# The two four-tap depthwise convolutions as matmuls with diagonal weights

### What does this kernel compute?

```python
def causal_dwconv(x, w, b):        # x: (B,S,C), w: (K,C)
    # out[s, c] = sum_k w[k, c] * x[s - (K-1) + k, c] + b[c], zeros before the start
    ...
xbc = silu(causal_dwconv(u_xbc, conv_w, conv_b))        # 1536 channels, 4 taps (ssd)
...
xc = causal_dwconv(u_x, conv_w, conv_b)                 # 1024 channels, 4 taps (lru)
r = sigmoid(einsum("bshi,hij->bshj", xb, wr) + br)      # xb = xc in blocks of 64
i = sigmoid(einsum("bshi,hij->bshj", xb, wi) + bi)
a = exp(-8 * r * softplus(-lam));  bx = sqrt(1 - a*a) * i * xc
h = scan(h * a + bx)
...
up = causal_dwconv(h @ w_ffn_up, ffn_conv_w, ffn_conv_b)  # 6144 channels, 3 taps
```

### What does the change do?

For the two four-tap convolutions, GpSimd multiplies the 128x128 identity with each tap's column of channel weights (four bf16 matrices per chunk and tile). ScalarE evicts the projection once, to bf16, behind the three halo columns; TensorE then accumulates four 128x512 matmuls of the shifted views into a fresh PSUM bank. In the xbc chains ScalarE applies bias and SiLU straight from that bank; in the lru chains it writes it twice with the bias, to f32 and to bf16. The four matrices lie in what was the accumulator (xbc) or in the buffer lm, which is used only later in the chain (lru). The product is of bf16 inputs instead of f32.

```diff
+    def view_bf(t, lo, hi, name):
+        v = Tile(t[:, :].bitcast(BF16)[:, lo:hi], name)
+        v.buf = t.buf
+        return v
+
+    def conv_pe_steps(b, gw, gd, halo, hidx, K, woff):
+        H = K - 1
+        ubf = view_bf(gw, 0, H + T, "ubf")
+        dg = [view_bf(gd, k * 128, (k + 1) * 128, f"dg{k}") for k in range(K)]
+        for k in range(K):
+            TS(dg[k][:], ident[:], cvec[:, woff + k:woff + k + 1], None, ALU.mult, None, [ident, cvec], [gd], eng="gpsimd")
+        CP(ubf[:, 0:H], halo[:, hidx, :], [halo], [gw], eng="gpsimd")
+        ACT(ubf[:, H:H + T], b[:], AF.Copy, [b], [gw])
+        banks.put([b])
+        CP(halo[:, hidx, :], ubf[:, T:T + H], [gw], [halo], eng="gpsimd")
+        yield
+        (bc_,) = yield from banks.get(1)
+        P.mm(bc_[:], [(dg[k][:], ubf[:, k:k + T]) for k in range(K)], R=[gd, gw], W=[bc_])
+        yield
+        return bc_
...
-        w, acc = yield from gens.get(2)
+        gw, gd = yield from gens.get(2)
...
-        yield from conv_steps(b, w, acc, halo_s, ch, 4, O_CWS + ch * 4, O_CBS + ch, AF.Silu, dst, dt_)
-        gens.put([w, acc])
+        bc_ = yield from conv_pe_steps(b, gw, gd, halo_s, ch, 4, O_CWS + ch * 4)
+        ACT(dst, bc_[:], AF.Silu, [bc_, cvec], dt_, bias=cvec[:, O_CBS + ch:O_CBS + ch + 1])
+        banks.put([bc_])
+        gens.put([gw, gd])
...
-        yield from conv_steps(b, w, xcf, halo_l, ch, 4, O_CWL + ch * 4, O_CBL + ch, None)
-        xcb = Tile(w[:, 0:T // 2].bitcast(BF16), "xcb")
-        xcb.buf = w.buf
-        ACT(xcb[:], xcf[:, 0:T], AF.Copy, [xcf], [xcb])
+        bc_ = yield from conv_pe_steps(b, w, lm, halo_l, ch, 4, O_CWL + ch * 4)
+        xcb = view_bf(w, 516, 516 + T, "xcb")
+        ACT(xcf[:, 0:T], bc_[:], AF.Identity, [bc_, cvec], [xcf], bias=cvec[:, O_CBL + ch:O_CBL + ch + 1])
+        ACT(xcb[:], bc_[:], AF.Identity, [bc_, cvec], [w], bias=cvec[:, O_CBL + ch:O_CBL + ch + 1])
+        banks.put([bc_])
```

### What does the profiler show before the change?

One profiled execution on the slowest core, in us unless ns is written; L12 is line 12 of the kernel. 1 busy time (PEld: TensorE's weight loads), 2 busy tenths in 40 slices (PEclk: granted clock), 3 DMA queues, 4 the chain that ended last, 5 costly groups with the idle time before them and its releaser, 6 DMA issues.

```text
span 2937.2 us, 30633 instructions; the slowest of 8 cores (2920.7 to 2937.2 us)
## 1 busy us (share of the span) xinstructions
PE 1687.6 (57%) x8518; PEld 845.9 (29%) x8518; DVE 1422.3 (48%) x1871; ACT 1296.3 (44%) x2266; POOL 715.7 (24%) x1076
## 2 busy tenths in 40 slices
PE   2530335364426647685664768566476855647685
PEld 1210112132313333332333333223333322333332
DVE  2630546456205582472558247245824724582472
ACT  2540464645423452472445247244524724452372
POOL 1111212122001340170134017013401711340171
PEclk9665666676657768898776889877688987768898
DMA  9358319897272102233210223321022332102232
GB/s 184 74 88 93 62 58 130 128 151 107 101 258 72 44 15 86 86 144 138 78 44 15 87 86 142 131 86 43 15 86 86 137 130 93 44 15 86 86 128 88
DMA packets 83720, 273.50 MB, mean 93 GB/s; under 512 B 5984, under 2 KB 52320, under 8 KB 58464
## 3 DMA queue, kind: packets, MB, share of 16 engines
q1 hardware_dynamic: 35712, 232.70, 22.3%
q0 software_dynamic: 47840, 38.83, 12.4%
HBM read 301.96 MB, written 47.19 MB: 119 GB/s over the span
## 4 chain that ended last, share of the span: by engine, by line
PE 30%; DVE 20%; issue 17%; ACT 12%; DMA 11%; POOL 9%; DVEq 1%; another core or an unknown queue 0%; POOLq 0%; ACTq 0%; SPq 0%
PE ps_bank L183 21%; DVE s_gen L316 9%; ACT s_gen L309 7%; PE ps_bank L1049 6%; DMA s_slot<-wscr 4%; DMA wscr<-p_a 3%; POOL s_halo_f L325 3%; DMA wscr<-w_in 3%; POOL s_regA L313 3%; POOL s_gen L325 2%; DVE s_h_tok L316 2%; PE ps_ptr L611 1%; DVE s_gen L707 1%; DVE s_ssm_state L313 1%; DVE s_ybuf L313 1%
## 5 line engine op out<-in xcount | busy, mean ns | idle before, releaser
L183 PE MATMUL ps_bank<-s_hT,s_slot 128*128 128x512 bf16 (+2 forms) x4160 | 904.4, 379 | 267.2 <-DMA s_slot<-wscr 141.8
L316 DVE SCALAR_TENSOR_TENSOR s_gen<-s_gen,s_cvec 128x512 f32<-128x512 f32 x846 | 664.6, 825 | 473.9 <-ACT s_gen L309 448.2
L183 PEld LDWEIGHTS ps_bank<-s_hT,s_slot 128*128 128x128 bf16 x4160 | 398.3, 106 | 759.8 <-issue 415.7
L309 ACT ACTIVATE s_gen<-ps_bank,s_cvec 128x512 f32<-128x512 f32 (+1 forms) x554 | 394.9, 733 | 258.8 <-PE ps_bank L183 258.4
L309 ACT ACTIVATE s_gen<-ps_bank 128x512 f32<-128x512 f32 x346 | 205.5, 594 | 456.8 <-POOL s_gen L325 279.9
L309 ACT ACTIVATE s_gen<-s_gen 128x512 f32<-128x512 f32 (+1 forms) x288 | 178.2, 627 | 116.0 <-DVE s_gen L316 105.4
L611 PE MATMUL ps_ptr<-s_ident,s_h_tok 128*128 128x128 bf16 x392 | 49.5, 306 | 307.3 <-DVE s_h_tok L316 307.3
L309 ACT ACT_TABLE_LOAD x109 | 139.8, 1283 | 192.8 <-PE ps_bank L183 92.7
L1049 PE MATMUL ps_bank<-s_slot,s_regA 128*128 128x512 bf16 x768 | 172.2, 388 | 62.2 <-POOL s_gen L325 46.7
L183 PE MATMUL ps_bank<-s_gen,s_bd 128*128 128x512 bf16 x128 | 62.1, 569 | 250.7 <-ACT s_gen L309 250.6
L183 PE MATMUL ps_bank<-s_ue,s_tri 128*128 128x128 f32 x544 | 115.1, 374 | 90.2 <-POOL s_ue L313 88.7
(11 more groups left out here) (124 smaller groups left out, 2151.1 us busy)
## 6 DMA issues: line engine op xcount, KB each, us to landing
s_slot<-wscr SPq DMA_DIRECT2D x194, 1024.0 KB, 5.0
s_x_tok<-x SPq DMA_DIRECT2D x32, 512.0 KB, 8.3
wscr<-w_up POOLq DMA_DIRECT2D x12, 1024.0 KB, 60.9
wscr<-w_in POOLq DMA_DIRECT2D x9, 1024.0 KB, 46.0
out<-s_x_tok SPq DMA_DIRECT2D x16, 512.0 KB, 2.6
wscr<-w_down POOLq DMA_DIRECT2D x6, 1024.0 KB, 94.5
wscr<-w_in POOLq DMA_DIRECT2D x8, 512.0 KB, 8.7
s_rowb<-rowb SPq DMA_DIRECT2D x1, 2584.0 KB, 12.1
```

Source lines behind the costliest of these rows:

```text
L183: inst = e.matmul(out, l, r, start=(i == 0), stop=(i == n - 1))
L309: return op("scalar", lambda e: e.activation(out=out, in_=in_, func=func, **kw), R, W, dur=0.22 + out.free_size() / 1200.0, aset=ASET.get( ...
L316: return op("vector", lambda e: e.scalar_tensor_tensor(out=out, in0=in0, scalar=scalar, in1=in1, op0=op0, op1=op1), R, W, dur=vdur(out))
```

### How long did it take before?

| | us |
|---|---|
| median of 3 runs | 2941.61 (2934.31 to 2941.72) |
| the profiled execution | 2938.7 |
| its span on the slowest core | 2937.2 |
| PE / VectorE / ScalarE / GpSimd busy | 1687.6 / 1422.3 / 1296.3 / 715.7 |
| granted TensorE clock, mean of that core | 0.764 |

### What happened to the run time?

The edit cost 2.8% of the run time.

The changed kernel takes 3022.2 us (median of 10 runs; before: 2941.3 us, median of 10 on the same chip). The ratio is 1.0275, 95% interval 1.0254 to 1.0296: 2.7% slower, where 2.6% faster was forecast.

The account below looks back on a forecast made before the run. The prediction took VectorE to bound both the xbc and the lru and SSD stretches. From 2942 us it added 15 (xbc) and took off 94 (lru: 46 prefix, 48 full tiles), about 2865 us, range 2780 to 2955.

Parts of the forecast that it names:

- The step that failed first: GpSimd: four 128x128 products a chunk at an estimated 0.45 us each, between 0.29 us and 1.34 us rows.
- just under: xbc stretch: GpSimd, at 4 x 0.45 us plus two halo copies, 2.4 us a chunk, stays just under TensorE.
- 15 were allowed: xbc stretch: no gain, becomes TensorE's; 2 us more a tile allowed, +15 us in all.
- this way to the other side: xbc stretch: products at 0.9 us, 4.2 us a chunk on GpSimd; +150 less 80, about 3010 us; chance of slower 0.17.
- The second step that failed: lru stretch: VectorE's 5 us of convolution leave a pair's path; four matmuls and extra ScalarE work put back about half.
- 94 us were forecast: lru stretch: total gain, 46 us in the four prefix tiles and 48 us in the full tiles.
- the 380 us that VectorE was to lose: VectorE: three multiply-adds removed per chunk, 154 chunks, at 825 ns, 2.5 us each, about 380 us.
- forecast 2.6: xbc stretch: TensorE needs 12 matmuls a chunk at 0.217 us, 2.6 us, where VectorE needed 2.5.
- 48, as forecast: Full tiles, lru stretch: VectorE loses 20 us of a stretch it bounds at 78%; 12 us each come through, 48 us.
- the 46 us forecast: Four prefix tiles, lru stretch: 11.5 us gained a tile, 46 us in all.
- 2.5 us were forecast: lru stretch of prefix tiles: 2.5 us gained a pair of chains, 4 us in the first pair of a tile.

### Why was the prediction wrong?

The forecast was 2865 us (range 2780 to 2955); the kernel took 3022 us, 2.7% slower than before.

**The main cause: building the diagonal matrices on GpSimd, in every tile, for every chunk.** A 128x128 product took 0.60 us and started every 0.77 us, since each waited 0.17 us for the one before, which writes the same tracked buffer. That is 3.07 us a chunk, 3.7 us with the halo copies and their waits, where before a chunk passed every 2.6 us (12 in the 31 us of the xbc stretch). With the products taken out of the loop and all else left in the program the kernel took 2867.8 us, ratio 0.9705 to before; with the same four matrices made by a single instruction of 1.10 us it took 2897.1 us, ratio 0.9803. The loss of the change is these products; without them it is a gain of 3%.

**The step that failed first** was a price: "I estimate those at 0.45 us each", which made 2.4 us a chunk on GpSimd, "just under" TensorE's 2.6 us. The nearest rows were a tiny copy (0.29 us) and a four times larger product (1.34 us), and the forecast drew a line between them. Measured were 0.60 us and the wait. The order of the two engines turned around: GpSimd became the limit of the xbc stretch, a full tile's xbc stretch grew from 57 to 68 us, and the eight tiles lost 66 us where 15 were allowed. With the xbc convolutions moved alone the kernel was 1.0255 times the time before.

The forecast had named this way to the other side, at 0.9 us a product and 3010 us. That this lies near the measured 3022 us is in part luck: it put +150 us on the xbc stretches, which grew by 66, and still counted 80 us gained elsewhere, where nothing was gained. The way lacked weight, since the margin between 2.4 and 2.6 us was much smaller than the uncertainty of a price that no row showed.

The Trainium skill (GPSIMD Engine Reference, section 4.1) calls one-input elementwise work on GpSimd "roughly line-rate". At the 1.2 GHz of its first table that would be, as an estimate from that page, 0.11 us for 128 elements a partition. The trace has 0.60 us, and the measurement decides. The runs point the same way: 128 columns took 0.60 us and 512 took 1.10 us; an estimate from these two, though they are different operations, leaves about 0.17 us for the 128 columns and 0.43 us that does not depend on them.

**The second step that failed** was that the products had no term at all in the lru stretch. They are written to a buffer of the chain's own six, of which the pool holds two sets for two chains; so they start when the pair before has finished, and six of a pair's eight came before the first chain's halo copy in GpSimd's list. In a prefix tile ScalarE then waited 7.25 us for GpSimd at the head of a pair instead of 3.57 us, and a pair took 23.0 us (566.43 to 589.38) instead of 20.1 (538.52 to 558.66). With the lru convolutions moved alone the kernel took 2954.1 us, ratio 1.0004: no gain, where 94 us were forecast. A smaller slip: the 380 us that VectorE was to lose used the mean of all multiply-adds, 0.825 us; those that went away had taken 0.77 us, and VectorE lost 340 us.

**What was right.** Without the products, TensorE does become the limit of the xbc stretch and neither gains nor loses there: 509 us over the tiles against 512, at 31.66 of 32 us busy and 2.67 us a chunk (forecast 2.6). The H and F tiles gain 62 us in the lru part (F tiles alone 48, as forecast). The four prefix tiles (S, S, S, H) gave less than the 46 us forecast: 11 us in the three S tiles and 14 in H. A pair with no SSD work beside it shortened only from 20.1 to 19.1 us, where 2.5 us were forecast.

**Still open.** Some 10 us of the 81 lie in feed-forward stretches whose code did not change. The products do not make it: averaged over the cores this part took 770 us before, 777 after and 776 without the products. How the 3.07 us of a chunk split in effect between instruction cost and the waits on the shared buffer (4 x 0.60 and 4 x 0.17 us by the trace) was not tried by itself. Nor was another order, with the halo copy ahead of the products.

### What carries over to other kernels?

When work moves to a free engine, price what feeds it as well, on the engine that makes it, and per instruction: here 0.9 us of matmuls needed 3.1 us of weight building in a queue that already carried copies on which the chain depended. When two engines come out as close as 2.4 and 2.6 us a chunk and one price is interpolated, the stretch can go either way, and the chance should say so. Constants that do not change between tiles are candidates for building once outside the loop: the run without the products shows what that could give (ratio 0.9705), though no run did it with the right matrices. One wide instruction in the loop (1.10 us against 3.07) gave 0.9803. And write small products to separate buffers, or track the parts of one: alternating between two, they started every 0.58 us instead of 0.77.

### What did the runs show of the hardware?

- GpSimd's instruction cost at small sizes: a 128x128 bf16 product with a column scalar took 0.60 us, a 128x512 bf16 product with a broadcast operand 1.10 us. Four times the elements for 1.8 times the time, though the two are not the same operation. A copy of three columns took 0.19 us.
- The products sometimes stretch when VectorE works at the same time. Of the 616, the 475 with no VectorE instruction beside them took 0.61 us on average, the 75 beside one with two inputs in SBUF 0.96 us, and half of these still took 0.60. One that began at 550.13 us in a prefix tile took 1.66 us. The small halo copies of the xbc chunks fell from 585 and 293 ns to 195 and 186 ns once VectorE had left that stretch, though their type changed too. By the Trainium skill (SBUF — State Buffer, "Who interferes with whom") a VectorE instruction with two inputs in SBUF contends with a GpSimd instruction that reads it; the trace agrees in part, since the first product below overlaps such an instruction and is not longer:

```profile
549.36 0.60 POOL L321 TENSOR_SCALAR s_gen<-s_ident,s_cvec 128x128 bf16<-128x128 bf16 x1
549.56 0.70 DVE L313 TENSOR_TENSOR s_gen<-s_gen 128x512 f32<-128x512 f32 x1
550.13 1.66 POOL L321 TENSOR_SCALAR s_gen<-s_ident,s_cvec 128x128 bf16<-128x128 bf16 x1 [0.17 <-POOL s_gen L321]
550.19 1.21 DVE L313 TENSOR_TENSOR s_ssm_state<-s_ssm_state,s_exb 128x1024 f32<-128x1024 f32 x1
```

- In the xbc stretch the denser stream of matmuls won nothing back through the clock. Without the products TensorE had a granted clock of 1.00, the 2.4 GHz level (31.66 of 32 us busy, 0.22 us a matmul). Before the change the stretch shows 0.88 on average, but that mean mixes two levels (columns as in the earlier trace rows):

```profile
1945.00:1968.70 23.70, 19.68 (x97) 9.02 (x95) 20.22 (x28) 17.38 (x29) 8.38 (x20) 1.00 0.48 174
1968.70:1985.00 16.30, 4.60 (x41) 3.27 (x42) 9.42 (x16) 4.31 (x8) 1.15 (x4) 0.50 0.01 2
```

In this window the clock was 1.00 while the projection's matmuls ran, at 0.22 us each (89 in 19.4 us). It stood at 0.50, the 1.2 GHz level, only after them, when TensorE was busy 4.60 of 16.30 us.
